# Low halves of the down-projection weights: a negative copy on ScalarE and an adding DMA from GpSimd in place of a VectorE subtraction

## The chip, the cores and the metric

The kernel runs on one core of one Trainium2 chip. The metric is the device time of one execution in microseconds (us). The core has five engines that are named here as the profile names them: PE (TensorE, with PEld for its weight loads), DVE (VectorE), ACT (ScalarE), POOL (GpSimd) and SP (SyncE, which issues most DMAs). Each runs its own list of instructions in order, and they meet only at semaphores.

## The reference

A decoder of two layers on 512 tokens with 1024 features, all in float32. A layer is a half-weighted feed-forward block, a mixer (differential attention beside a chunked gating unit), a cross-attention on 256 memory tokens, and a second half-weighted feed-forward block. There are therefore four feed-forward blocks (F = 0 to 3 below), and each computes

```python
h = h + 0.5 * swiglu(rms_norm(h, ffn_norm[i]), ffn_wgu[i], ffn_wd[i])

def swiglu(x, wgu, wd):
    gate, up = jnp.split(x @ wgu, 2, axis=-1)     # 1024 -> 2 x 2816
    return (jax.nn.silu(gate) * up) @ wd          # 2816 -> 1024, the down-projection
```

The change touches only how the weights `wd` of the four down-projections are prepared for TensorE.

## The kernel before, in words

**Two halves for each operand.** TensorE multiplies operands in a rounded 32-bit form (float32r). To keep float32 accuracy every operand is split: its high half is the value rounded to float32r, its low half is the value minus the high half. A product is then three matmuls, high by high, high by low and low by high (`product`, lines 2002 to 2006; in the rows the weights' low half is `wn_lo`).

**A feed-forward block.** The 2816 hidden features are 22 tiles of 128. Four of them are made by plain products (`whole_unit`, `third_unit`). The other 18 (`FAST`) are made by `fast_step`, which needs seven parts for each tile. The down-projection runs between these parts: the hidden tiles are cut into eight chunks c (two tiles each for c = 0 and 1, three tiles for c = 2 to 7, `chunk_tiles`), and a chunk has eight output tiles m. `first_chunk` does c = 0 before the fast steps; the loop over n = 0 to 18 at lines 2279 to 2290 does c = 1 to 6 in three gaps of each step; `last_chunk` does c = 7. From n = 4 on a chunk takes three steps (r = 0, 1, 2), and each step holds eight of its 24 products: in step r = 0 the gaps hold m = 0, then m = 1, then the first two products of m = 2.

**Pieces of the weights.** For a chunk the weights arrive by SP's DMAs as two units, DA and DB, into `raw`, a buffer of two slots. A unit is split into two pieces, so a chunk has pieces p = 0 to 3 (`piece`, `raw_quarter`), each of which serves two output tiles m = 2p and 2p+1. The last chunk has two pieces, and its second unit goes to `more_hi` and `more_lo` instead. That is 30 pieces for each block, 120 in all. A piece is 128 partitions by 768 elements (512 for c = 0 and 1). `wn_hi` and `wn_lo` hold two pieces at a time: piece p takes the place of piece p-2.

- ACT makes the high half (`down_round`, line 841; the copy is at line 849). It first waits until PE has done the output tiles that used the place (`d_done`).
- DVE makes the low half (`down_split`, line 1462; the subtraction is at line 1465).
- After piece 0 and 2 DVE increments `wn_ready`, on which PE waits before the first product of m = 0 and m = 4. After piece 1 and 3 it increments `w_split`. PE waits on that before m = 2 and m = 6, and SP waits on it before it loads the next unit into the slot of `raw`.

**Order of the work.** It is written out by hand for each engine. On ACT `down_round(c, 1)` and `down_round(c, 2)` stand in step r = 0, `down_round(c, 3)` in r = 1 and `down_round(c + 1, 0)` in r = 2 (lines 902 to 933); chunk 2's first piece is rounded at n = 4 (line 905), the last chunk's at lines 938 and 943. SP's order is `ffn_order` (line 73): the loads of DA and DB stand in one queue with the loads of the fast tiles (`sraw`), so a load that waits holds back those behind it. POOL has no work inside a block but one small power (`inverse_rms`) near its start, and the sums of squares (`stage_sums`) at its end, which start with a memset.

Of the kernel before, what the change touches and what calls it, by code (L numbers as in the profile page):

```python
# [27 lines left out]
UP1 = 0  # L28
# [80 lines left out]
def macaron_kernel(nc, x, mem, positions, ffn1_norm, ffn1_wgu, ffn1_wd, mix_norm, w_in,  # L109
# [12 lines left out]
    with ctx:  # L122
# [214 lines left out]
        wn_rounded = sem("wn_rounded")  # L337
        wn_ready = sem("wn_ready")
        d_done = sem("d_done")
        d_read = sem("d_read")  # L340
# [107 lines left out]
        def wn_no(F, n):  # L448
            return F * 16 + n

        def wn_rounded_no(F, n):
            return F * 32 + n
# [124 lines left out]
        def _(pool):  # L577
# [27 lines left out]
            def stage_sums(L, stage, stats_before):  # L605
# [5 lines left out]
                for m in range(KT):  # L611
                    if (L, stage, m) != (LAYERS - 1, 3, KT - 1):
                        add_square(tile_no(L, stage, m) - KT, sum_no(L, stage, m) - 1, m % 2)

            for L in range(0, LAYERS):
                inverse_rms(L * 4 + 1)
                stage_sums(L, 0, 1)
                inverse_rms(L * 4 + 2)
                pool.wait_ge(small_loaded, L * 64 + 64)
                pool.affine_select(out=wsr[:, :, :], in_=wsr[:, :, :], compare_op=ALU.is_ge, fill=0.0,  # L620
                                   base=0, pattern=[[0, HEADS], [-1, P]], channel_multiplier=1)\
                    .then_inc(ws_masked, 1)
# [23 lines left out]
        def _(act):  # L646
# [99 lines left out]
            def ffn(L, f, up, stage, rb_no, gain, next_gain, next_unit):  # L746
# [450 lines left out]
        def _(dve):  # L1197
# [124 lines left out]
            def ffn(L, f, up, stage, stat_no, next_gain, next_unit):  # L1322
# [132 lines left out]
                def third_split(half):  # L1455
                    u = up + FFN_AT["N", 3]
                    dve.wait_ge(wn_rounded, wn_rounded_no(F, 1 + half))
                    dve.tensor_tensor(out=n3_half(n3_lo, half), in0=n3_half(raw[:, u % 2, :], half),
                                      in1=n3_half(n3_hi, half).bitcast(f32), op=ALU.subtract)\
                       .then_inc((wn_ready, w_split)[half], 1)  # L1460
# [37 lines left out]
                if at_first:  # L1498
# [8 lines left out]
                    whole_gate(1)  # L1507
                    down_split(0, 0)
                    whole_scale(1)
                    whole_product(1)  # L1510
                    down_split(0, 1)
                    whole_low(1)
# [4 lines left out]
                    pair_low(3)  # L1517
                    down_split(0, 2)
                    whole_gate(2)
                    down_split(0, 3)  # L1520
                    whole_scale(2)
# [17 lines left out]
                    add_part(0, 6)  # L1539
                    down_split(1, 0)  # L1540
                    add_part(0, 7)
                    down_split(1, 1)
                else:
# [8 lines left out]
                    whole_gate(1)  # L1552
                    down_split(0, 0)
                    whole_scale(1)
                    whole_product(1)
                    down_split(0, 1)
                    whole_low(1)
# [3 lines left out]
                    pair_low(3)  # L1561
                    down_split(0, 2)
                    whole_gate(2)
                    down_split(0, 3)
                    whole_scale(2)
# [14 lines left out]
                    add_part(0, 3)  # L1580
                    down_split(1, 0)
                    add_part(0, 4)
                    down_split(1, 1)
                    add_part(0, 5)
# [3 lines left out]
                for n in range(FAST):  # L1588
# [6 lines left out]
                    if n == 4:  # L1595
                        down_split(c, 0)
                    if n >= 2:
# [13 lines left out]
                    if n == 0:  # L1611
# [3 lines left out]
                        add_gap(0, 1)  # L1615
                        down_split(1, 2)
                    elif n < 4:
                        form_sums(n + 1)
                        up1(n - 1)
                        add_gap(n, 0)  # L1620
                        if n == 1:
                            down_split(1, 3)
                        gate1(n - 1)
# [3 lines left out]
                    else:  # L1627
                        up1(n - 1)
                        add_gap(n, 0)
                        if n + 1 < FAST:  # L1630
                            form_sums(n + 1)
                        if r == 0:
                            down_split(c, 1)
                        if r == 2:
                            down_split(c + 1, 0)
# [3 lines left out]
                        if r == 0:  # L1639
                            down_split(c, 2)  # L1640
                        gate1(n - 1)
                        if r == 1:
                            down_split(c, 3)
                        up0(n - 1)
# [7 lines left out]
                add_gap(FAST, 1)  # L1652
                down_split(CHUNKS - 1, 0)
                dve.wait_ge(w_rounded, base + FFN_UNITS)
                u = up + FFN_UNITS - 1
                dve.tensor_tensor(out=more_lo[:, 0, :], in0=raw[:, u % 2, 0:1536], in1=more_hi[:, 0, :].bitcast(f32),
                                  op=ALU.subtract)
                gate1(FAST - 1)
# [3 lines left out]
                add_gap(FAST, 2)  # L1662
                down_split(CHUNKS - 1, 1)
                hid_low(fast_tile(FAST - 1), G[:, (FAST - 1) % 2, :])
# [336 lines left out]
        def _(pe):  # L2001
# [58 lines left out]
            def ffn(L, f, up, stage):  # L2060
# [63 lines left out]
                def first_chunk():  # L2124
                    pe.wait_ge(hid_ready, hid_no(F, 1))
                    for m in range(KT):
# [3 lines left out]
                        if m % 2 == 0:  # L2130
                            if p % 2 == 0:
                                pe.wait_ge(wn_ready, wn_no(F, 2 + p // 2))
                            else:
                                wait_split("DA" if p == 1 else "DB", 0)
# [7 lines left out]
                def gap(n, g):  # L2142
                    c, gaps = gap_products(n)
                    tiles = chunk_tiles(c)
                    for m, t in gaps[g]:
                        p = m // 2
                        if t == 0:
# [8 lines left out]
                            if m % 2 == 0:  # L2156
                                if p % 2 == 0:
                                    pe.wait_ge(wn_ready, wn_no(F, 2 + 2 * c + p // 2))
                                else:
                                    wait_split("DA" if p == 1 else "DB", c)  # L2160
# [8 lines left out]
                def last_chunk():  # L2169
# [11 lines left out]

                    pe.wait_ge(wn_ready, wn_no(F, 2 + 2 * c))
                    pe.wait_ge(u0_read, fast_no(F, FAST - 3))
# [484 lines left out]
```

## Time and profile before

| | |
|---|---|
| device time, median of 2 runs | 2100.7 us (2100.58 and 2100.82) |
| span of the profiled execution, first to last instruction | 2098.5 us |
| the time of its run beside the span | about 2.2 us more |
| mean granted clock of TensorE | 0.998 |
| PE busy | 2084.8 us, 99% |
| DVE busy | 1645.2 us, 78% |
| ACT busy | 986.8 us, 47% |
| POOL busy | 149.6 us, 7% |
| DMA, share of the 16 engines | 31.5% on SP's queue, 0.8% on ACT's, none on POOL's |

The span is the time from the first to the last instruction of one profiled execution; the device time of a run has a little around it. The busy share of PE is that of pipelined matmuls: each lasts longer (393 ns for 512 columns) than the distance to the next one. DVE's share is high but PE is the engine that is never without work.

### The profile page before, as it was taken

To read this page: it belongs to the slowest core of one execution; us is meant where nothing else is said; L and a number is where in the kernel's file an instruction comes from. 1 tells how busy PE (TensorE), PEld (TensorE's weight loads), DVE (VectorE), ACT (ScalarE), POOL (GpSimd) and SP (SyncE) were. 2 spreads that over 40 slices of the span, in tenths; PEclk is the share of its full clock that TensorE was granted. 3 is DMA by queue.
4 is the path that set the end of the run, shared out by engine and by line. 5 is a ranking of instruction groups with operands and counts; after the bars stand their busy time and mean duration, and the time that the engine had idled before them with its cause. 6 is when DMAs were issued, how large, how long until landed. Compare 5 with 4: busy or idle time off the path is not lost.

```text
span 2098.5 us, 32639 instructions
## 1 busy us (share of the span) xinstructions
PE 2084.8 (99%) x13143; PEld 1867.3 (89%) x13143; DVE 1645.2 (78%) x2460; ACT 986.8 (47%) x1491; POOL 149.6 (7%) x114
## 2 busy tenths in 40 slices
PE   9999999999999999999999999999999999999998
PEld 7999998889888889999889999988898888999997
DVE  7998886658654789888799988766686458898885
ACT  6444444446433544444454444343464345444442
POOL 0000003100120300000110000030002111000001
PEclk9999999999999999999999999999999999999999
DMA  6333323323231343332233333243233224333321
GB/s 197 101 112 99 103 86 113 124 81 101 96 106 41 92 129 107 118 100 91 75 116 116 106 111 106 66 142 99 81 102 104 77 66 135 91 111 103 100 85 56
DMA packets 268018, 212.14 MB, mean 101 GB/s; under 512 B 7422, under 2 KB 234332, under 8 KB 267868
## 3 DMA queue, kind: packets, MB, share of 16 engines
q1 hardware_dynamic: 264608, 205.55, 31.5%
q10 hardware_dynamic: 3260, 4.51, 0.8%
q8 instruction: 105, 1.72, 0.3%
q14 instruction: 45, 0.37, 0.1%
HBM read 207.93 MB, written 2.10 MB: 100 GB/s over the span
## 4 chain that ended last, share of the span: by engine, by line
PE 98%; ACT 1%; issue 0%; DVE 0%; POOL 0%; POOLq 0%; DVEq 0%; ACTq 0%
PE ps L2004 21%; PE ps L2005 20%; PE ps L2006 20%; PE ps L2220 11%; PE ps L2222 11%; PE ps L2221 11%; PE ps L2493 1%; PE ps L2451 0%; PE ps L2371 0%; PE ps L2561 0%; PE ps L2298 0%; PE ps L2498 0%; PE ps L2025 0%; PE ps L2018 0%; PE ps L2047 0%
## 5 line engine op out<-in xcount | busy, mean ns | idle before, releaser
L2005 PE MATMUL ps<-hid_lo,wn_hi 128*128 128x512 f32 x640 | 251.7, 393 | 0.0
L2004 PE MATMUL ps<-hid_hi,wn_hi 128*128 128x512 f32 x640 | 251.5, 393 | 0.0
L2006 PE MATMUL ps<-hid_hi,wn_lo 128*128 128x512 f32 x640 | 249.0, 389 | 0.0
L1473 DVE SCALAR_TENSOR_TENSOR h<-ps,h 128x512 f32<-128x512 f32 x224 | 153.0, 685 | 31.3 <-PE ps L2006 31.0
L668 ACT ACTIVATE w_hi<-raw 128x2048 fp32r<-128x2048 f32 x61 | 116.8, 1915 | 123.6 <-PE ps L2006 91.4
L2220 PE MATMUL ps<-t_hi,form_hi 128*128 128x256 f32 x576 | 159.6, 277 | 0.0
L2222 PE MATMUL ps<-t_hi,form_lo 128*128 128x256 f32 x576 | 159.6, 277 | 0.0
L2220 PE MATMUL ps<-hn_hi,form_hi 128*128 128x256 f32 x576 | 159.5, 277 | 0.0
L2222 PE MATMUL ps<-hn_hi,form_lo 128*128 128x256 f32 x576 | 159.4, 277 | 0.0
L2222 PE MATMUL ps<-t_hi,more_lo 128*128 128x256 f32 x576 | 159.3, 277 | 0.0
L2221 PE MATMUL ps<-t_lo,form_hi 128*128 128x256 f32 x576 | 159.2, 276 | 0.0
L2221 PE MATMUL ps<-hn_lo,form_hi 128*128 128x256 f32 x576 | 159.2, 276 | 0.0
L2220 PE MATMUL ps<-t_hi,more_hi 128*128 128x256 f32 x576 | 159.0, 276 | 0.0
L2221 PE MATMUL ps<-t_lo,more_hi 128*128 128x256 f32 x576 | 159.0, 276 | 0.0
L1203 DVE TENSOR_TENSOR w_lo<-raw,w_hi 128x2048 fp32r<-128x2048 f32 x49 | 114.3, 2333 | 48.8 <-ACT w_hi L668 48.7
L2004 PE MATMUL ps<-hn_hi,w_hi 128*128 128x512 f32 x376 | 147.8, 393 | 0.6 <-DVE w_lo L1275 0.5
L2006 PE MATMUL ps<-hn_hi,w_lo 128*128 128x512 f32 x376 | 146.6, 390 | 0.0
L2005 PE MATMUL ps<-hn_lo,w_hi 128*128 128x512 f32 x376 | 146.4, 389 | 0.0
L2006 PEld LDWEIGHTS ps<-hid_hi,wn_lo 128*128 128x128 f32 x640 | 120.3, 188 | 26.8
L597 POOL TENSOR_TENSOR sumsq<-sumsq,tmp 128x512 f32<-128x512 f32 x63 | 111.1, 1764 | 371.7 <-ACT tmp L679 366.1
L2004 PEld LDWEIGHTS ps<-hid_hi,wn_hi 128*128 128x128 f32 x640 | 120.1, 188 | 19.3
L2005 PEld LDWEIGHTS ps<-hid_lo,wn_hi 128*128 128x128 f32 x640 | 120.1, 188 | 16.4
(344 smaller groups left out, 5975.6 us busy)
## 6 DMA issues: line engine op xcount, KB each, us to landing
sraw<-in_ffn_wgu_dram SPq DMA_DIRECT2D x144, 512.0 KB, 4.9
raw<-in_ffn_wd_dram SPq DMA_DIRECT2D x48, 512.0 KB, 3.8
raw<-in_ffn_wd_dram SPq DMA_DIRECT2D x80, 256.0 KB, 4.1
raw<-in_w_in_dram SPq DMA_DIRECT2D x40, 512.0 KB, 4.4
raw<-in_cross_wkv_dram SPq DMA_DIRECT2D x32, 512.0 KB, 4.0
raw<-in_ffn_wgu_dram SPq DMA_DIRECT2D x30, 512.0 KB, 4.8
raw<-in_w_out_dram SPq DMA_DIRECT2D x16, 512.0 KB, 4.3
raw<-in_cross_wq_dram SPq DMA_DIRECT2D x16, 512.0 KB, 3.8
```

Source lines behind the costliest of these rows:

```text
L597: pool.tensor_tensor(out=sumsq[:, :], in0=sumsq[:, :], in1=tmp[:, m2, :], op=ALU.add)\
L668: act.activation(w_hi[:, s, :], raw[:, s, :], ACT.Copy).then_inc(w_rounded, 1)
L1203: dve.tensor_tensor(out=w_lo[:, s, 0:z], in0=raw[:, s, 0:z], in1=w_hi[:, s, 0:z].bitcast(f32), op=ALU.subtract).then_inc(w_split, 1)
L1473: dve.scalar_tensor_tensor(out=h[:, m, :], in0=ps[:, down_bank(c, m), :], scalar=0.5, in1=h[:, m, :], op0=ALU.mult, op1=ALU.add).then_inc( ...
L2004: pe.matmul(dst, a_hi, b_hi, start=start, stop=False)
L2005: pe.matmul(dst, a_hi, b_lo, start=False, stop=False)
L2006: return pe.matmul(dst, a_lo, b_hi, start=False, stop=stop)
L2220: pe.matmul(dst, a_hi, b_hi, start=start and k == 0, stop=False, skip_group_check=not start)
L2221: pe.matmul(dst, a_hi, b_lo, start=False, stop=False, skip_group_check=not start)
L2222: last = pe.matmul(dst, a_lo, b_hi, start=False, stop=k == 3, skip_group_check=not start)
L2493: pe.matmul(ps[:, 4 + 2 * b + br, 0:N], q_part[r, hd, q], k_part[r, hd, 0:N], start=n == 0, stop=False)
```

## The change

Each low half is now made in two steps. ACT writes the negative of the high half into the place of the low half, by a second copy with scale -1. POOL then issues a DMA that adds the raw weights to it, so the place holds raw minus high. POOL waits for the DMA's semaphore, and only then increments `wn_ready` or `w_split`, and only then goes on to its next piece. All `down_split` calls are taken out of DVE's list. The two pieces of the fourth plain unit keep their subtraction on DVE and signal the first of them by a semaphore of their own (`third_low`), and the split of the last unit into `more_lo` has one too (`last_low`), on which POOL waits before it increments `w_split` by 2. DVE waits on `w_split` before it splits the first unit of the next stage.

```diff
@@ pool (GpSimd)
+            def add_low(F, c, p):
+                u = (UP1 if F % 2 == 0 else UP2) + FFN_AT["DA" if p < 2 else "DB", c]
+                pool.wait_ge(wn_rounded, wn_rounded_no(F, 3 + 4 * c + p))
+                pool.dma_start(piece(wn_lo, hid_lo, c, p), raw_quarter(u, p, len(chunk_tiles(c))), accum_op=ALU.add)\
+                    .then_inc(low_added, 16)
+                pool.wait_ge(low_added, 16 * (F * 30 + 4 * c + p + 1))
+                if (c, p) == (0, 1):
+                    pool.wait_ge(w_split, unit_no(F // 2, u) + 2)
+                if (c, p) == (CHUNKS - 1, 1):
+                    pool.wait_ge(last_low, F + 1)
+                pool.sem_inc((wn_ready, w_split)[p % 2], 2 if (c, p) == (CHUNKS - 1, 1) else 1)
+
+            def down_lows(F):
+                for c in range(CHUNKS):
+                    for p in range(4 if c < CHUNKS - 1 else 2):
+                        add_low(F, c, p)
+
             for L in range(0, LAYERS):
                 inverse_rms(L * 4 + 1)
+                down_lows(2 * L)
                 stage_sums(L, 0, 1)
...
                 inverse_rms(L * 4 + 4)
+                down_lows(2 * L + 1)
                 stage_sums(L, 3, 4)
@@ act (ScalarE), down_round
-                    act.activation(piece(wn_hi, hid_hi, c, p), raw_quarter(u, p, len(chunk_tiles(c))), ACT.Copy)\
-                       .then_inc(wn_rounded, 1)
+                    act.activation(piece(wn_hi, hid_hi, c, p), raw_quarter(u, p, len(chunk_tiles(c))), ACT.Copy)
+                    act.activation(piece(wn_lo, hid_lo, c, p), raw_quarter(u, p, len(chunk_tiles(c))), ACT.Copy,
+                                   scale=-1.0).then_inc(wn_rounded, 1)
@@ dve (VectorE)
-                def down_split(c, p):
-                    u = up + FFN_AT["DA" if p < 2 else "DB", c]
-                    dve.wait_ge(wn_rounded, wn_rounded_no(F, 3 + 4 * c + p))
-                    dve.tensor_tensor(out=piece(wn_lo, hid_lo, c, p), in0=raw_quarter(u, p, len(chunk_tiles(c))),
-                                      in1=piece(wn_hi, hid_hi, c, p).bitcast(f32), op=ALU.subtract)\
-                       .then_inc((wn_ready, w_split)[p % 2], 2 if (c, p) == (CHUNKS - 1, 1) else 1)
...
+                dve.wait_ge(w_split, unit_no(L, next_unit) + 2)
                 split_unit(L, next_unit)
@@ pe (TensorE)
                 def third_unit():
-                    pe.wait_ge(wn_ready, wn_no(F, 1))
+                    pe.wait_ge(third_low, F + 1)
```

## Rows read from the trace of the kernel before

**Rows 1.** The page's head: span; busy time, share and instructions of each engine.
```profile
span 2098.5 us, 32639 instructions
PE 2084.8 (99%) x13143; PEld 1867.3 (89%) x13143; DVE 1645.2 (78%) x2460; ACT 986.8 (47%) x1491; POOL 149.6 (7%) x114
```

**Rows 2.** Chain of work that ended last: share of the span by engine.
```profile
PE 98%; ACT 1%; issue 0%; DVE 0%; POOL 0%; POOLq 0%; DVEq 0%; ACTq 0%
```

**Rows 3.** One chunk's three steps (F = 0): busy us by engine, clock, DMA share.
```profile
160.41:205.70 45.29, 45.29 (x325) 42.30 (x324) 39.95 (x58) 20.98 (x32) 0.00 (x0) 1.00 0.35 105
```

**Rows 4.** Groups by line: tiles, count, busy us, mean ns, idle before.
```profile
L1465 DVE TENSOR_TENSOR wn_lo<-raw,wn_hi 128x768 fp32r<-128x768 f32 (+1 forms) x116 | 102.8, 886 | 3.7 <-ACT wn_hi L849 3.6
L849 ACT ACTIVATE wn_hi<-raw 128x768 fp32r<-128x768 f32 (+1 forms) x116 | 91.1, 786 | 37.8 <-PE ps L2006 34.4 <-DMA raw<-in_ffn_wd_dram 3.4
```

**Rows 5.** Timeline (start us, us), last chunk of F = 0: ACT and PE.
```profile
321.28 0.85 ACT L849 ACTIVATE wn_hi<-raw 128x768 fp32r<-128x768 f32 x1 [1.73 <-PE ps L2006]
...
327.90 0.40 PE L2004 MATMUL ps<-hid_hi,wn_hi 128*128 128x512 f32 x1
...
329.54 0.85 ACT L849 ACTIVATE wn_hi<-raw 128x768 fp32r<-128x768 f32 x1 [1.06 <-PE ps L2006]
330.30 1.47 ACT L941 ACTIVATE more_hi<-raw 128x1536 fp32r<-128x1536 f32 x1
...
334.77 0.40 PE L2004 MATMUL ps<-hid_hi,wn_hi 128*128 128x512 f32 x1
...
336.42 0.85 ACT L849 ACTIVATE wn_hi<-raw 128x768 fp32r<-128x768 f32 x1 [0.64 <-PE ps L2006]
...
344.31 0.40 PE L2004 MATMUL ps<-hid_hi,more_hi 128*128 128x512 f32 x1
```

**Rows 6.** Timeline, chunk 1 of F = 0: ACT, PE.
```profile
68.30 1.14 ACT L849 ACTIVATE wn_hi<-raw 128x512 fp32r<-128x512 f32 x2
...
72.62 0.40 PE L2004 MATMUL ps<-hid_hi,wn_hi 128*128 128x512 f32 x1
```

**Rows 7.** Timeline: a square on ACT and the POOL addition that it releases.
```profile
343.89 0.61 ACT L679 ACTIVATE tmp<-h 128x512 f32<-128x512 f32 x1
...
344.59 3.00 POOL L597 TENSOR_TENSOR sumsq<-sumsq,tmp 128x512 f32<-128x512 f32 x2 [29.49 <-ACT tmp L679]
```

**Rows 8.** Timeline of SP's issues around the step of Rows 14.
```profile
170.95 0.88 SPq L513 DMA_DIRECT2D raw<-in_ffn_wd_dram  x2
176.71 0.99 SPq L525 DMA_DIRECT2D sraw<-in_ffn_wgu_dram  x2
```

**Rows 9.** DMA issues from 170 to 176 us: KB each, us to landing.
```profile
raw<-in_ffn_wd_dram SPq DMA_DIRECT2D x1, 256.0 KB, 4.0
```

**Rows 10.** Groups of POOL's instructions by line.
```profile
L635 POOL TENSOR_TENSOR rh<-rh,rs 128x4 f32<-128x4 f32 x8 | 1.6, 199 | 0.6
```

**Rows 11.** Timeline: one VectorE operation beside a POOL addition and alone.
```profile
714.76 4.31 POOL L597 TENSOR_TENSOR sumsq<-sumsq,tmp 128x512 f32<-128x512 f32 x2 [8.20 <-ACT tmp L679]
...
716.47 1.46 DVE L1332 TENSOR_TENSOR t_raw<-tb 128x256 f32<-128x256 f32 x1
...
720.19 0.42 DVE L1332 TENSOR_TENSOR t_raw<-tb 128x256 f32<-128x256 f32 x1
```

**Rows 12.** DMA issues on the page: KB each, median us to landing.
```profile
out_dram<-o_sb SPq DMA_DIRECT2D x8, 256.0 KB, 2.6
...
raw<-in_ffn_wgu_dram SPq DMA_DIRECT2D x8, 128.0 KB, 8.5
```

**Rows 13.** Timeline, step n = 4 of F = 0: ACT, PE.
```profile
116.13 0.83 ACT L849 ACTIVATE wn_hi<-raw 128x768 fp32r<-128x768 f32 x1
...
119.22 0.40 PE L2004 MATMUL ps<-hid_hi,wn_hi 128*128 128x512 f32 x1
```

**Rows 14.** Timeline, step r = 0 of chunk 3 of F = 0: ACT, PE.
```profile
168.44 0.84 ACT L849 ACTIVATE wn_hi<-raw 128x768 fp32r<-128x768 f32 x1
...
174.13 0.40 PE L2004 MATMUL ps<-hid_hi,wn_hi 128*128 128x512 f32 x1
```

More of the change, by code:

```diff
@@ L338, in macaron_kernel @@
         wn_ready = sem("wn_ready")
+        low_added = sem("low_added")
+        third_low = sem("third_low")
+        last_low = sem("last_low")
         d_done = sem("d_done")
@@ L448, in wn_no @@
         def wn_no(F, n):
-            return F * 16 + n
+            return F * 15 + n
         def wn_rounded_no(F, n):
@@ L1459, in third_split @@
                                       in1=n3_half(n3_hi, half).bitcast(f32), op=ALU.subtract)\
-                       .then_inc((wn_ready, w_split)[half], 1)
-                def down_split(c, p):
-                    u = up + FFN_AT["DA" if p < 2 else "DB", c]
-                    dve.wait_ge(wn_rounded, wn_rounded_no(F, 3 + 4 * c + p))
-                    dve.tensor_tensor(out=piece(wn_lo, hid_lo, c, p), in0=raw_quarter(u, p, len(chunk_tiles(c))),
-                                      in1=piece(wn_hi, hid_hi, c, p).bitcast(f32), op=ALU.subtract)\
-                       .then_inc((wn_ready, w_split)[p % 2], 2 if (c, p) == (CHUNKS - 1, 1) else 1)
+                       .then_inc((third_low, w_split)[half], 1)
                 def add_part(c, m):
@@ L1507, in ffn @@
                     whole_gate(1)
-                    down_split(0, 0)
                     whole_scale(1)
                     whole_product(1)
-                    down_split(0, 1)
                     whole_low(1)
@@ L1517, in ffn @@
                     pair_low(3)
-                    down_split(0, 2)
                     whole_gate(2)
-                    down_split(0, 3)
                     whole_scale(2)
@@ L1539, in ffn @@
                     add_part(0, 6)
-                    down_split(1, 0)
                     add_part(0, 7)
-                    down_split(1, 1)
                 else:
@@ L1552, in ffn @@
                     whole_gate(1)
-                    down_split(0, 0)
                     whole_scale(1)
                     whole_product(1)
-                    down_split(0, 1)
                     whole_low(1)
@@ L1561, in ffn @@
                     pair_low(3)
-                    down_split(0, 2)
                     whole_gate(2)
-                    down_split(0, 3)
                     whole_scale(2)
@@ L1580, in ffn @@
                     add_part(0, 3)
-                    down_split(1, 0)
                     add_part(0, 4)
-                    down_split(1, 1)
                     add_part(0, 5)
@@ L1594, in ffn @@
                         second_plain(n)
-                    if n == 4:
-                        down_split(c, 0)
                     if n >= 2:
@@ L1615, in ffn @@
                         add_gap(0, 1)
-                        down_split(1, 2)
                     elif n < 4:
@@ L1620, in ffn @@
                         add_gap(n, 0)
-                        if n == 1:
-                            down_split(1, 3)
                         gate1(n - 1)
@@ L1631, in ffn @@
                             form_sums(n + 1)
[L1632 to L1635, printed above, removed]
                         if n + 1 < FAST:
@@ L1638, in ffn @@
                         add_gap(n, 1)
-                        if r == 0:
-                            down_split(c, 2)
                         gate1(n - 1)
-                        if r == 1:
-                            down_split(c, 3)
                         up0(n - 1)
@@ L1652, in ffn @@
                 add_gap(FAST, 1)
-                down_split(CHUNKS - 1, 0)
                 dve.wait_ge(w_rounded, base + FFN_UNITS)
@@ L1656, in ffn @@
                 dve.tensor_tensor(out=more_lo[:, 0, :], in0=raw[:, u % 2, 0:1536], in1=more_hi[:, 0, :].bitcast(f32),
-                                  op=ALU.subtract)
+                                  op=ALU.subtract).then_inc(last_low, 1)
                 gate1(FAST - 1)
@@ L1662, in ffn @@
                 add_gap(FAST, 2)
-                down_split(CHUNKS - 1, 1)
                 hid_low(fast_tile(FAST - 1), G[:, (FAST - 1) % 2, :])
@@ L2131, in first_chunk @@
                             if p % 2 == 0:
-                                pe.wait_ge(wn_ready, wn_no(F, 2 + p // 2))
+                                pe.wait_ge(wn_ready, wn_no(F, 1 + p // 2))
                             else:
@@ L2157, in gap @@
                                 if p % 2 == 0:
-                                    pe.wait_ge(wn_ready, wn_no(F, 2 + 2 * c + p // 2))
+                                    pe.wait_ge(wn_ready, wn_no(F, 1 + 2 * c + p // 2))
                                 else:
@@ L2180, in one @@
                         return down_tile(down_bank(c, m), tiles[n], weights, n == 0, n == 2)
-                    pe.wait_ge(wn_ready, wn_no(F, 2 + 2 * c))
+                    pe.wait_ge(wn_ready, wn_no(F, 1 + 2 * c))
                     pe.wait_ge(u0_read, fast_no(F, FAST - 3))
```

## The prediction

> **What bounds the kernel now.** I read the head of the page first: PE is busy for 2084.8 of 2098.5 us, so 13.7 us is all the time in which it is not, start and end of the program included [rows 1]. The chain of work that ended last says the same: 98% of it is PE, and DVE has no share that shows [rows 2]. Then one chunk of the down-projection by windows: over three steps of the fast loop, 45.29 us, PE has no idle time at all, DVE is busy for 39.95 and ACT for 20.98 us, POOL not at all [rows 3]. The reader is to see two things. Nothing that shortens another engine's work can gain more than 13.7 us (0.7%). And as PE never waits in these stages, every wait that the change puts before a product comes through to the end in full. So the question is one of slack: how long before PE's first use is a piece ready, and how much later will it be?
>
> **What is removed.** 120 subtractions on DVE (30 pieces in each of four blocks), about 0.886 us each, some 106 us [rows 4]. They lie beside PE's work; I count the relief at nothing, with 13.7 us as the bound of a gain.
>
> **What is added on ACT.** 120 copies like the first one. A copy of 768 elements lasts 0.85 us, and the next instruction starts 0.76 us after it (329.54 to 330.30) [rows 5]; for 512 elements a pair takes 1.14 us [rows 6]. That is about 0.76 x 120 = 91 us on an engine that is busy for less than half of a chunk [rows 3]: the cover is ACT's idle time, and its later copies start at most 0.8 us later. I take nothing for it, except that the piece is complete on ACT only 0.76 us later: start + 0.76 + 0.85. If the cover were gone, the price would be those 0.76 us at each tight piece below.
>
> **What is added on POOL: the delay X.** X runs from the end of ACT's second copy to PE's start. It has the hand-over to POOL, the issue, the transfer, the hand-over back, and POOL's increment. Before, POOL issues no DMA, and nothing adds in a DMA, so X must be bounded.
> - Hand-over: a square ends at 344.50 and POOL starts at 344.59, 0.09 us [rows 7]. Three of them: 0.27.
> - Transfer: an add has to read the source (384 KB) and the old contents (384 KB). The nearest row with 768 KB is the load of a three-tile unit: two DMAs issued from 170.95 on, 0.44 us each [rows 8], the second landing 4.0 us after its issue [rows 9]: 0.44 + 4.0 = 4.44.
> - POOL's issue against SP's 0.44: a small POOL operation takes 0.20 [rows 10], a full addition 4.31 / 2 = 2.15 [rows 11], so -0.24 to +1.7. I take +0.5, an estimate nearer to the small operation, since no data pass through the engine.
>
> X = 0.27 + 4.44 + 0.5 = 5.2 us. The lower end is a DMA out of SBUF, 256 KB in 2.6 us [rows 12]: 2.6 - 0.24 + 0.27 = 2.6. The upper end is the slowest group of issues, 8.5 us [rows 12]: about 8.8. I take 5.2, as the 768 KB row is the nearest in bytes and stage.
>
> The Trainium skill, DMA: Bandwidth & Descriptors, section "Anatomy of one DMA — SWDGE (gpsimd) path", fits a DMA issued by GpSimd at about 2.0 us plus its bytes at 436 GB/s. For 393,216 bytes that is an estimate of 2.9 us, X about 3.2 with the hand-overs, and the sum below would be 16 us instead of 58. No row here shows such a DMA.
>
> **The slack of each piece** is PE's first use minus the end of ACT's second copy. Two bounds hold it short: ACT must wait for PE to free the place, and its list puts the copy where it is.
> - Chunk 2, piece 0 (step n = 4): ACT starts at 116.13, would end at 117.74, PE needs it at 119.22 [rows 13]. Slack 1.48.
> - Piece 1 of chunks 2 to 6, five in a block: 168.44 + 1.61 = 170.05 against 174.13 [rows 14]. Slack 4.08.
> - Last chunk: a product of three matmuls takes 0.68 us (14 of them from 334.77 to 344.31 [rows 5]). Its piece 1 is rounded at 336.42 and ready on ACT at 338.03; PE needs it six products after 334.77, at 338.86. Slack 0.83. Its piece 0: 331.15 against 336.13, slack 4.98. Chunk 6, piece 3: 322.89 against two products after 327.90, 329.26, slack 6.37 [rows 5].
> - Chunk 1, piece 0, in F = 0 alone, where these copies come late: 69.44 against 72.62 [rows 6], slack 3.18.
> - The others have a step or most of one (15.1 us, a third of 45.29 [rows 3]) between the freed place and the use.
>
> **The sum** for a delay X, each term only where it is positive: 4 x [(X - 1.48) + 5 (X - 4.08) + (X - 0.83) + (X - 4.98) + (X - 6.37)] + (X - 3.18). For X = 5.2: 4 x (3.72 + 5.60 + 4.37 + 0.22) + 2.02 = 57.7 us. The waits do not overlap: after each, PE's releases and with them all later copies move along. The profiled execution has a span of 2098.5 us [rows 1] and its runs took some 2.2 us more, 2100.7 in the median; on that, 2100.7 + 57.7 = **2158 us**.
>
> **What moves with it.** POOL takes the pieces one at a time, each held until the one before has landed; they come about 11 us apart (45.29 / 4), so an X of 5.2 leaves POOL free. Behind the last piece of a block stand the memset and the sums of squares; the first addition starts at 344.59 [rows 7], and the last piece would be done by 338.03 + 5.2 = 343.2, so nothing is late. On SP, piece 1 now releases its slot of `raw` later: the load at 170.95 moves to about 175.2. The load behind it in the queue goes at 176.71 [rows 8], so it is not pushed. In chunk 1 of F = 0 two pieces come from ACT together [rows 6] and POOL does them in turn, so the second releases its slot about 2X after the first copy; the fast tile's load behind it is late then, and would be the next thing to show. I count it at nothing for X near 5. The last piece's increment also gates the next stage's first load and DVE's split of it, but PE is late by nearly the same time.
>
> **Rivals.**
> 1. The add is as cheap as a short transfer. For it: stores of 256 KB land in 2.6 us [rows 12], and the load that stood beside the tight piece of a step (170.95 [rows 8]) now comes after the add. Against it: the add must read twice. At X = 2.6 only the two shortest slacks are passed: 4 x (1.12 + 1.77) = 12 us, 2112. It decides below X = 4.69, where the sum is 42 us (2%): no change that can be told. This is the case that ends on the other side, and the Trainium skill's fit above belongs to it. Chance 0.36.
> 2. The add is longer than its traffic. One way: POOL's building of the DMA and DVE's two-input operations get in each other's way. A DVE operation of 0.42 us took 1.46 while POOL added [rows 11], and DVE is busy for 39.95 of 45.29 us of a chunk [rows 3]. One more 1.04 us in X gives 6.24 and 2193; at the upper end, X = 8.8, the sum is 4 x (7.32 + 23.6 + 7.97 + 3.82 + 2.43) + 5.6 = 186 and the time 2287. Chance 0.16. The Trainium skill, SBUF — State Buffer, section "Who interferes with whom", has a VectorE operation with two SBUF inputs contend only with a GpSimd instruction that reads SBUF, and infers that building descriptors needs the write interface. By that, the 1.04 us falls away and X stays at 5.2; rows 11 show only the reading case.
> 3. DVE's freed time helps PE: at best 2087 us, all 13.7 us back. The chain has nothing for it, and even that gain is within 2%. Chance 0.02, left for something unseen.
>
> **How the numbers follow.** My forecast, X from 4.7 to 6.2 (2143 to 2191), has 0.46. A change of 2% is about what a measurement of this kernel can tell from none; 42 us is reached at X = 4.69. So slower by over 2% is 0.46 + 0.16 = 0.62, within 2% is 0.36, faster 0.02. The range reaches from rival 1's lower end, 2112, to X = 8 in rival 2: 4 x (6.52 + 19.6 + 7.17 + 3.02 + 1.63) + 4.8 = 157, 2257. Some 0.08 of rival 2 lies above and a little of rivals 1 and 3 below. For slower alone, 2143 to 2257.
>
> **What would show it.** In the profile of the changed kernel PE's waits should name POOL before products with `wn_lo`: in each block one long one in the last chunk (about 4.4 us), one at n = 4 (3.7), five of about 1.1 us in r = 0 steps; some 28 in all, and one in chunk 1 of F = 0. DVE's busy time should fall by about 106 us and ACT's rise by about 91. From ACT's second copy to PE's start should be 5.2 us. If these waits are missing and the time moves by under 20 us, the add is short (rival 1). If waits also come before pieces 2 and 3 of every chunk, it is over 8 us. If PE waits elsewhere, on `sraw` or on ACT's later copies, the sum was made at the wrong places.

## Result: 3.6% slower, and the profile after

The changed kernel takes 2176.15 us in the median of two runs (2173.91 and 2178.39) against 2100.7 before, a ratio of 1.0359 (95% interval 1.0329 to 1.0389). The forecast was 2158, with a range of 2112 to 2257. The profiled span is 2172.2 us, 73.7 more than before.

The head of the page after. [rows 1] answers to it.

```profile
span 2172.2 us, 32878 instructions
PE 2105.5 (97%) x13143; PEld 1878.5 (86%) x13143; DVE 1556.4 (72%) x2340; ACT 1065.8 (49%) x1611; POOL 300.4 (14%) x234
```

PE has the same 13143 matmuls. Its idle time went from 13.7 to 66.7 us (2172.2 - 2105.5), which is 53.0 of the 73.7; the other 20.7 us are in its busy time. Most of them are matmuls that became longer behind long stalls (8.0 and 5.9 us, below); and at each of some 30 stalls PE's next start slips by 0.16 us more than the idle time shows. DVE's busy time fell by 88.8 us, ACT's rose by 79.0. That is less than the 106 and 91 of the prediction only because busy time counts the moment once in which two instructions of an engine overlap (the second copy below starts at 180.22, the first ends at 180.33). Added up one by one, DVE's instructions lost 105.4 us and ACT's gained 92.4.

PE's waits after: engine and line, what was waited for, us in total, times, the longest.

```profile
PE ps L1994 <- POOLq L628: 28.4, 25, 4.6
PE ps L1994 <- issue: 21.7, 5, 5.4
PE ps L2022 <- POOL rb L589: 2.8, 1, 2.8
PE ps L2210 <- DVE U L1419: 2.4, 1, 2.4
```

L628 is POOL's increment behind the adding DMA, L1994 the first matmul of a product. The row with "issue" is, by its places, the same wait under another name: four of its five stand ahead of chunk 2's first product (the one at 127.95 below among them), the fifth, 0.62 us, ahead of chunk 1's in F = 0. The third row is at the program's start and is no part of this. The fourth was not in the sum: it is met again below.

Step r = 0 of chunk 3 of F = 0 (timeline: start, us; in brackets the idle time and what ended it), which answers to [rows 14]:

```profile
179.49 0.84 ACT L871 ACTIVATE wn_hi<-raw 128x768 fp32r<-128x768 f32 x1
180.22 0.84 ACT L872 ACTIVATE wn_lo<-raw 128x768 fp32r<-128x768 f32 x1
...
181.35 1.27 POOL L621 DMA_DIRECT2D wn_lo<-raw  x1 [13.85 <-ACT wn_lo L872]
...
185.90 0.47 PE L1994 MATMUL ps<-hid_hi,wn_hi 128*128 128x512 f32 x1 [0.56 <-POOLq L628]
```

From the end of ACT's second copy (180.22 + 0.84 = 181.06) to PE's start are 4.84 us. That is the delay X; the prediction had 5.2. The hand-over to POOL is 0.29 and POOL's issue 1.27. Step n = 4 of F = 0, which answers to [rows 13]:

```profile
119.50 0.83 ACT L871 ACTIVATE wn_hi<-raw 128x768 fp32r<-128x768 f32 x1
120.23 0.83 ACT L872 ACTIVATE wn_lo<-raw 128x768 fp32r<-128x768 f32 x1
...
121.36 1.26 POOL L621 DMA_DIRECT2D wn_lo<-raw  x1 [27.20 <-ACT wn_lo L872]
...
127.95 0.76 PE L1994 MATMUL ps<-hid_hi,wn_hi 128*128 128x512 f32 x1 [5.19 <-issue]
128.51 0.63 PE L1995 MATMUL ps<-hid_lo,wn_hi 128*128 128x512 f32 x1
128.94 0.63 PE L1996 MATMUL ps<-hid_hi,wn_lo 128*128 128x512 f32 x1
```

Here X is 127.95 - 121.06 = 6.89 us, and the matmuls behind the stall last 0.63 us instead of 0.40, at a distance of 0.43 instead of 0.23. The stretch from 118 to 129 us: what the DMA engines moved in 40 equal slices (0.275 us each) and the DMA issues (KB each, us to landing); after them the same of the whole execution from the page (medians):

```profile
GB/s 30 0 0 0 0 0 0 0 0 0 0 0 6 112 89 225 324 302 281 322 341 345 339 315 277 344 291 203 205 197 194 205 197 123 8 0 0 0 0 0
...
sraw<-in_ffn_wgu_dram SPq DMA_DIRECT2D x2, 512.0 KB, 4.3
wn_lo<-raw POOLq DMA_DIRECT2D x1, 384.0 KB, 6.4
```

```profile
sraw<-in_ffn_wgu_dram SPq DMA_DIRECT2D x144, 512.0 KB, 6.4
wn_lo<-raw POOLq DMA_DIRECT2D x88, 384.0 KB, 4.4
```

The add at n = 4 lands 2.0 us later than the median add, and 1 MB for a fast tile is ahead of it. SP issues that load just before POOL issues the add at 121.36:

```profile
120.50 0.99 SPq L528 DMA_DIRECT2D sraw<-in_ffn_wgu_dram  x2
```

The two hardly share the DMA engines: the add's first packet starts at 125.14, the load's last at 125.52, and the rate falls from about 300 GB/s to about 200 there.

Laying the start times of the same products of both kernels side by side gives where PE falls behind, against the terms of the prediction:

| place | predicted | measured |
|---|---|---|
| chunk 2, piece 0 (n = 4), four stalls | 14.9 | 21.9 |
| slower matmuls behind them | 0 | 8.0 |
| piece 1 of chunks 2 to 6, twenty stalls | 22.4 | 17.5 |
| last chunk, with slower matmuls behind its stalls | 18.4 | 22.7 |
| chunk 1, piece 0, F = 0 | 2.0 | 0.9 |
| late load of a fast tile, F = 0 | 0 | 2.7 |
| sum | 57.7 | 73.7 |

Of the 22.7 us in the last chunk about 5.9 are slower matmuls behind the stalls of F = 1 to 3 (3.7 to 4.6 us of idle time each); in F = 0 there are two stalls, 1.0 and 2.4 us, and no slower matmuls behind them.

### The profile page after: what moved, and what is told of

It is laid out like the page before. It is cut to its first block, busy times and chain, and to the rows that moved or that the text cites. A ratio compares the mean times of both kernels' runs of the same rounds, so it can differ in the third digit from the quotient of the medians.

```text
span 2172.2 us, 32878 instructions
## 1 busy us (share of the span) xinstructions
PE 2105.5 (97%) x13143; PEld 1878.5 (86%) x13143; DVE 1556.4 (72%) x2340; ACT 1065.8 (49%) x1611; POOL 300.4 (14%) x234
## 4 chain that ended last, share of the span: by engine, by line
PE 83%; DMA 7%; ACT 4%; issue 3%; DVE 2%; SPq 0%; POOLq 0%; POOL 0%; DVEq 0%; ACTq 0%
PE ps L1994 19%; PE ps L1995 18%; PE ps L1996 18%; PE ps L2210 8%; PE ps L2212 8%; PE ps L2211 8%; DMA wn_lo<-raw 6%; ACT wn_lo L872 1%; ACT wn_hi L871 1%; PE ps L2483 1%; DMA raw<-in_ffn_wd_dram 1%; DMA raw<-in_ffn_wgu_dram 0%; PE ps L2441 0%; DMA sraw<-in_ffn_wgu_dram 0%; PE ps L2361 0%
## 5 line engine op out<-in xcount | busy, mean ns | idle before, releaser
L1994 PE MATMUL ps<-hid_hi,wn_hi 128*128 128x512 f32 x640 | 259.1, 405 | 50.1 <-POOLq L628 28.4
L621 POOL DMA_DIRECT2D wn_lo<-raw x116 | 145.8, 1257 | 1121.8 <-ACT wn_lo L872 971.4
L1995 PE MATMUL ps<-hid_lo,wn_hi 128*128 128x512 f32 x640 | 256.3, 401 | 0.0
L1996 PE MATMUL ps<-hid_hi,wn_lo 128*128 128x512 f32 x640 | 253.4, 396 | 0.0
L1994 PEld LDWEIGHTS ps<-hid_hi,wn_hi 128*128 128x128 f32 x640 | 122.9, 192 | 76.0 <-issue 38.8
L1994 PE MATMUL ps<-hn_hi,w_hi 128*128 128x512 f32 x376 | 147.8, 393 | 0.7 <-DVE w_lo L1298 0.5
```

The lines of the kernel that those rows point to most:

```text
L621: pool.dma_start(piece(wn_lo, hid_lo, c, p), raw_quarter(u, p, len(chunk_tiles(c))), accum_op=ALU.add)\
L1994: pe.matmul(dst, a_hi, b_hi, start=start, stop=False)
L1995: pe.matmul(dst, a_hi, b_lo, start=False, stop=False)
L1996: return pe.matmul(dst, a_lo, b_hi, start=False, stop=stop)
```

## Experiments

The theory of the waits says: the time is PE's waits for the few pieces whose add lands after their slack, and what follows from these waits on the clock. The rivals put it on the copies (A), on the number of copies and DMAs wherever they stand (B), or expect DVE's freed time to be worth something (C). Each was timed beside runs of the kernel before on the same chip, which took 2100.3 to 2100.4 us in the median; the ratios are to these. The changed kernel itself was timed only twice, 2173.91 and 2178.39, so a difference to its 2176.15 is good to 2 or 3 us.

### The copies alone

```diff
 (kernel before, down_round on ACT)
-                    act.activation(piece(wn_hi, ...), raw_quarter(...), ACT.Copy).then_inc(wn_rounded, 1)
+                    act.activation(piece(wn_hi, ...), raw_quarter(...), ACT.Copy)
+                    act.activation(piece(wn_lo, ...), raw_quarter(...), ACT.Copy, scale=-1.0).then_inc(wn_rounded, 1)
```

> The kernel before with ScalarE's 120 negative copies alone: VectorE still subtracts, after the second copy, and writes over it. Theory of the waits (the 75 us are PE waiting for pieces whose adding DMA lands later than their slack, and the slower clock after the long ones): a piece is ready on ScalarE 0.76 us later and VectorE's subtraction needs about 0.9 us more, which passes only the slack of 0.83 us in the last chunk; 0 to 5 us, 2101 to 2106. Rival A (the copies themselves cost, by ScalarE coming late everywhere): the twenty stalls of 0.7 to 1.2 us at piece 1 of chunks 2 to 6 are already here, +15 to +25 us, 2116 or more.

Measured: 2103.26 us, ratio 1.0014 (1.0004 to 1.0023). The copies cost 3 us of the 75. ACT's idle time was their cover, as the prediction had it; rival A falls (at piece 1 of chunks 2 to 6 PE falls behind by nothing).

### Three, eight and ten pieces back on DVE

```diff
+ON_DVE = ((2, 0), (7, 0), (7, 1))      # then with (2, 1) ... (6, 1), then with (1, 0), (1, 1)
...
 (add_low, POOL)
+                if (c, p) in ON_DVE:
+                    return
 (down_round, ACT: one copy for these; down_split on DVE at its old places in the list)
```

> The changed kernel, but pieces (2,0), (7,0) and (7,1) of each block, 12 of 120, go back to one copy and VectorE's subtraction. Theory of the waits: the stalls at n = 4 (21.9 us and 8.0 us of slower matmuls behind them) and in the last chunk (22.7 us) go, the twenty at piece 1 (17.5 us) and those in chunk 1 of F = 0 (0.9 and 2.7 us) stay: about 2176 - 53 = 2123. Rival B (the cost lies in the number of copies and DMAs, through traffic or contention, wherever they stand): 12 of 120 give back a tenth of 75 us, 2168.

> As the run with three pieces, and piece 1 of chunks 2 to 6 goes back to VectorE too: 32 of 120 pieces subtracted, 88 added by DMA. Theory of the waits: only chunk 1 of F = 0 is left, 0.9 and 2.7 us: about 2104, no difference from before that can be measured. Rival B: 32 of 120 give back 20 us, 2156. Rival C (VectorE's freed time is worth something once the waits are gone): under 2100, 2087 at the least.

> As the run with eight pieces of each block on VectorE, and pieces 0 and 1 of chunk 1 too (40 of 120 subtracted, 80 added by DMA). Theory: in F = 0 these two pieces come from ScalarE together, GpSimd does them in turn, the second frees its slot of raw late, and the fast tile's load behind it in SyncE's queue is late; the wait of 2.0 us for U at n = 2 of F = 0 and the 0.6 us ahead of chunk 1 go: 2.6 us under the run with eight, 2106, within 0.3% of before. Rival: the wait at n = 2 has another cause (ScalarE's second copies) and stays, 2109. Rival C (VectorE's freed time is worth something): under 2100.

Measured: 2125.95 us (ratio 1.0125, 1.0110 to 1.0140), 2108.88 (1.0037, 1.0024 to 1.0050) and 2103.30 (1.0013, 1.0004 to 1.0022). Twelve of 120 pieces are worth 50.2 us, another twenty 17.1, the last eight 5.6. PE's waits with eight pieces on DVE:

```profile
PE ps L2238 <- DVE U L1432: 2.0, 1, 2.0
PE ps L2022 <- DVE wn_lo L1503: 1.5, 4, 0.6
...
PE ps L2022 <- issue: 0.6, 1, 0.6
```

With ten, the first and the third row are gone. 80 of the 120 adding DMAs are still there then, and with them the time is that of the copies alone (2103.3 each). So an adding DMA at a piece with slack costs nothing that shows, and rival B falls. Rival C falls too: 80 subtractions fewer on DVE, and the kernel is no faster than before.

The wait for U at n = 2 of F = 0, with eight pieces on DVE, then with ten (ACT, timeline):

```profile
86.16 1.06 ACT L830 ACTIVATE form_hi<-sraw 128x1024 fp32r<-128x1024 f32 x1 [3.75 <-DMA sraw<-in_ffn_wgu_dram]
...
90.43 1.06 ACT L836 ACTIVATE form_hi<-sums 128x1024 fp32r<-128x1024 f32 x1 [2.67 <-DVE sums L1467]
```

```profile
85.76 1.06 ACT L836 ACTIVATE form_hi<-sums 128x1024 fp32r<-128x1024 f32 x1 [0.98 <-PE ps L2248]
```

With eight, ACT waits 3.75 us for the fast tile's load, and its next rounding (L836) starts at 90.43; with ten, that starts at 85.76 and waits for PE. This fits the chain that the prediction named and counted at nothing: POOL does the two pieces of chunk 1 in turn, the slot of `raw` comes free late, and the load behind it in SP's queue is late. ACT's second copies are not the cause: with all of them in place, in the copies alone and in the run with a copying DMA below, PE falls behind by nothing at n = 2. The kernel with eight had been 5 us above its expectation; the two pieces of chunk 1 were worth 5.6 us in the medians, where the two waits show 2.6. In the profiled executions (2105.97 and 2102.20 us) the difference is 3.8 us, and all of it has come about by n = 2 of F = 0; the rest of the 5.6 lies within the spread of the five times with eight, 2105.97 to 2109.57.

### Later issue

```diff
+                for n in range(8):
+                    pool.memset(scratch[:, n:n + 1], 0.0).then_inc(delayed, 1)
+                pool.wait_ge(delayed, 8 * (F * 30 + 4 * c + p + 1))
                 pool.dma_start(piece(wn_lo, hid_lo, c, p), ..., accum_op=ALU.add)
```

> The changed kernel with eight one-column memsets on GpSimd ahead of each adding DMA, so that each is issued about 0.9 us later. Theory of the waits: every piece whose wait shows gets it in full: eight in each of four blocks (piece 0 of chunk 2, piece 1 of chunks 2 to 6, two in the last chunk) and one in chunk 1 of F = 0, 33 x 0.9 = +30 us, about 2206. Rival B: nothing is added in traffic and GpSimd is idle for over 1100 us between pieces, so the time stays within 5 us of 2176.

Measured: 2189.51 us, 13.4 more than the changed kernel, neither 30 nor under 5. POOL's group of memsets shows why (count, then busy us and mean ns):

```profile
L624 POOL MEMSET scratch<- 128x1 f32 x960 | 39.2, 110 | 1086.9 <-ACT wn_lo L877 945.5 <-DMA wn_lo<-raw 131.0 <-POOLq L633 7.7
```

The memsets overlap: 39.2 / 120 = 0.33 us for eight, not 0.9. The stalls at piece 1, mostly 0.55 to 0.6 us before, are mostly 0.92 to 1.0 now, so the delay is 0.40 us; 33 x 0.40 would be 13.2. The size of the delay was misjudged, not what it does: PE's waits for POOL grew from 50.1 us (28.4 + 21.7 above) to 61.5:

```profile
PE ps L1999 <- POOLq L633: 37.8, 24, 5.1
PE ps L1999 <- issue: 23.7, 5, 6.4
```

The twenty at piece 1 got the delay in full. Elsewhere it is less even, so that the sum comes near 33 x 0.40 is in part luck: at n = 4 two of the four stalls hardly grew (5.24 us in F = 0 after 5.19), where the run with the load held, below, shows that something other than the issue sets the landing.

### High halves first

```diff
+                    for _, t in gaps[g]:                        # wait: only ACT's second copy
+                        highs(down_bank(c, m), tiles[t], wn_hi[:, a:a + P], t == 0)
+                    (wait for the low half)
+                    for _, t in gaps[g]:
+                        low(down_bank(c, m), tiles[t], wn_lo[:, a:a + P], t == 2)
```

> The changed kernel, but at the short pieces (piece 0 of chunk 2, piece 1 of chunks 2 to 6, both pieces of the last chunk) TensorE first does the matmuls that need the high half alone and waits for the low half only after them. Theory of the waits: slack grows by four matmuls of 0.23 us at piece 1 (0.92 us, more than its stalls of 0.6 in most), by six at n = 4 (1.4), by eight in the last chunk (1.8): 17 + 4 x 1.4 + 4 x 1.8 = 30 us less, about 2146. Rival B (the cost lies in the number of DMAs and copies): the same work is done, 2176.

Measured: 2143.72 us (ratio 1.0207, 1.0192 to 1.0222), 32.4 less. Of the twenty waits at piece 1 one is left, of 0.25 us; those at n = 4 are 3.8 to 4.1 us and those in the last chunk 1.9 to 2.8.

```profile
PE ps L2138 <- POOLq L628: 24.4, 9, 4.1
```

The same 120 DMAs land in the same median time, 4.4 us; only the place of PE's wait moved. So the gain is slack, and rival B falls again.

### A filled stall

```diff
+                                for _ in range(20):             # 10 ahead of the last chunk's second piece
+                                    pe.matmul(ps[:, bank, :], hn_hi[:, 0, 0:P], hid_hi[:, hid_slot(t), :], start=True, stop=True)
                                 pe.wait_ge(wn_ready, ...)
```

> The changed kernel with 20 matmuls of no use ahead of the wait at n = 4 and 10 ahead of the wait for the last chunk's second piece, written to a bank that the next product starts anew: they fill about 4.6 and 2.3 us of the stalls. Theory: the slower matmuls behind the long stalls (8 us in all at n = 4, some 3 to 4 us in the last chunk) come from a granted clock that falls in a stall, so they go: about 2165, with a granted clock of 1.00 behind the stalls. Rival: the slow stretch has another cause (operands that come late, traffic), the time stays at 2176 or rises by what of the filling passes the stalls.

Measured: 2165.77 us (ratio 1.0311, 1.0294 to 1.0329), 10.4 less, with 120 matmuls more. Windows of 4 us behind the stalls at n = 4 of F = 0 and 1, of the changed kernel and then of this one (busy us of PE, PEld, DVE, ACT, POOL; granted clock; DMA share; GB/s):

```profile
127.95:131.95 4.00, 4.00 (x14) 3.29 (x15) 0.32 (x1) 0.00 (x0) 0.00 (x0) 0.64 0.02 4
839.39:843.39 4.00, 4.00 (x10) 3.13 (x11) 0.00 (x0) 0.00 (x0) 0.00 (x0) 0.50 0.02 4
```

```profile
129.50:133.50 4.00, 3.98 (x25) 3.61 (x26) 1.61 (x2) 0.23 (x1) 0.00 (x0) 1.00 0.01 4
841.40:845.40 4.00, 3.96 (x25) 3.56 (x26) 1.57 (x2) 0.19 (x1) 0.00 (x0) 1.00 0.00 0
```

PE is busy in both. In the changed kernel the mean granted clock is 0.50 to 0.64 there, that is 1.2 GHz for all or most of the window, and 10 to 14 matmuls fit in; with the stall filled it stays at 2.4 GHz and 25 fit in. The wait itself is no shorter: in F = 0 the filling lasts 4.72 us and 0.87 us of idle time follow. So the slower matmuls come from the clock, which falls after PE stood still for 5 us. Place by place the profiled execution of this run is 6.4 us shorter at n = 4 and 3.9 in the last chunk.

### The load held

```diff
 (ffn_loads, SP)
                             sp.wait_ge(s_split, fast_no(F, i - 2))
+                        if i == 6:
+                            sp.wait_ge(low_added, 16 * (F * 30 + 4 * 2 + 1))
```

> The changed kernel, but SyncE issues the load of fast tile 6 (1 MB in two DMAs) only when the adding DMA of chunk 2's first piece has landed; before, it is issued about 1 us ahead of that DMA. Theory: the add at n = 4 takes 6.4 us instead of 4.9 because this load is ahead of it; held back, it lands in 4.9, the four stalls fall from 5.3 to 3.8 us, 6 us less, 2170. Rival: the add is longer there for another reason; landing and stall stay, 2176. If the load is then late for its own use, waits on the fast tile's buffer appear instead.

Measured: 2167.37 us (ratio 1.0322, 1.0307 to 1.0338), 8.8 less. The DMA issues around n = 4 of F = 0, and PE behind the stall:

```profile
sraw<-in_ffn_wgu_dram SPq DMA_DIRECT2D x2, 512.0 KB, 4.3
wn_lo<-raw POOLq DMA_DIRECT2D x1, 384.0 KB, 4.4
```

```profile
126.40 0.77 PE L1996 MATMUL ps<-hid_hi,wn_hi 128*128 128x512 f32 x1 [3.12 <-issue]
126.96 0.63 PE L1997 MATMUL ps<-hid_lo,wn_hi 128*128 128x512 f32 x1
```

The add lands in 4.4 us instead of 6.4, and the four stalls are 3.1 us instead of 5.2 to 5.4: 4 x 2.2 = 8.8. The prediction's term here was 3.72, so without the load in its way it would have been somewhat too large (PE's start slips by 3.3 us). The load is not late for its own use. That the medians differ by 8.8 us too is in part luck: the profiled execution, the slowest of the four at 2170.50 us, is only 3.4 us under that of the changed kernel. The stalls at n = 4 are 8.7 us less in it, but other places are slower, two of them by the clock: behind the 2.3 us wait for U in F = 0 and the 2.5 us stall in the last chunk of F = 0 the matmuls ran at 1.2 GHz, where the changed kernel's profiled execution kept 2.4 GHz behind waits of 2.4 us at both places.

### A copy in place of the add

```diff
-                pool.dma_start(piece(wn_lo, hid_lo, c, p), raw_quarter(...), accum_op=ALU.add)
+                pool.dma_start(piece(wn_lo, hid_lo, c, p), raw_quarter(...))
```

> The changed kernel with a plain copying DMA in place of the adding one: the subtraction is left out, the low half then holds the raw weights. Theory of the prediction (an add reads twice, so its transfer is that of 768 KB): the landing of 4.4 us in the median falls by about 1 us; the twenty stalls at piece 1 go and the other thirteen fall by 1 us: 17 + 13 = 30 us less, 2146. Rival D (the addition costs nothing beside a copy, the 4.4 us are the fixed cost of a DMA from GpSimd and its bytes): the landing stays and the time is within 3 us of 2176.

Measured: 2143.51 us (ratio 1.0206, 1.0191 to 1.0222), 32.6 less. POOL's issues and the landing (medians):

```profile
L621 POOL DMA_DIRECT2D wn_lo<-raw x116 | 88.6, 764 | 1165.7 <-ACT wn_lo L872 1093.7 <-DMA wn_lo<-raw 43.8 <-issue 20.7
```

```profile
wn_lo<-raw POOLq DMA_DIRECT2D x88, 384.0 KB, 2.9
```

The landing falls from 4.4 to 2.9 us. 0.5 of the 1.5 us is POOL's issue (764 ns against 1257 for the add). The rest is the transfer. Of the 32.6 us, the twenty stalls at piece 1 give 17 (one of 0.3 us is left) and the last chunk 9.6. At n = 4 the stalls are still 4.5 to 4.7 us: there the copy, too, is behind the load of 1 MB (the issues from 118 to 126 us).

```profile
wn_lo<-raw POOLq DMA_DIRECT2D x1, 384.0 KB, 5.9
```

For the rates, one DMA alone in its stretch, cut into 40 equal slices: the add of the changed kernel from 352.5 to 358 us (0.14 us a slice), then the copy from 176 to 181 us (0.125 us a slice; behind it another load begins).

```profile
GB/s 0 0 0 0 0 0 0 0 0 0 0 0 0 0 0 0 22 156 201 209 186 201 209 194 194 209 194 194 209 194 194 97 0 0 0 0 0 0 0 0
DMA packets 400, 0.39 MB, mean 72 GB/s; under 512 B 16, under 2 KB 400, under 8 KB 400
```

```profile
GB/s 0 0 0 0 0 0 0 0 0 0 0 0 0 0 0 139 377 401 393 393 401 410 393 222 17 0 0 0 0 0 0 0 0 0 0 66 197 229 229 180
```

The same 0.39 MB go at about 200 GB/s with the add and at about 393 without, in some 2.0 and 1.0 us: twice the time. The Trainium skill, Collectives: The Full Stack, section "The bandwidth ceiling: the fold count and why AG ≠ RS ≠ AR", says of the adding step of a collective that not the addition but the second source read costs, and gives a ratio of 1.93 between copying and adding. The ratio here, 393 / 200 = 1.97, agrees; the run shows that the addition doubles the time of the transfer, and does not tell the second read from the addition itself.

### Both cures, all pieces still added by DMA

```diff
 (the edits of "high halves first" and of "the load held" together)
```

> All 120 pieces still added by DMA; high halves first at the short pieces and the load of fast tile 6 held until the add at n = 4 has landed. Theory of the waits: the two gains are at the same stalls only at n = 4, whose stall goes from 3.9 us to about 1.7 and loses the slower matmuls behind it: 4 x 2.2 and up to 4 x 1.2 us less than the run with the high halves first (2143.7), 2130 to 2135. Rival (the held load only moves the contention, and its own use waits): 2143 or more.

Measured: 2129.21 us (ratio 1.0145, 1.0129 to 1.0160), 14.5 less than with the high halves first alone, slightly more than expected and within the spread of its four times (2126.0 to 2134.1). The stall at n = 4 of F = 0 is 1.68 us, and behind it the clock stays at 2.4 GHz:

```profile
127.90 0.96 PE L2140 MATMUL ps<-hid_hi,wn_lo 128*128 128x512 f32 x3 [1.68 <-POOLq L630]
```

```profile
127.90:131.90 4.00, 4.00 (x29) 3.82 (x30) 3.42 (x6) 1.58 (x3) 0.00 (x0) 1.00 0.73 203
```

No kernel here is faster than the one before: the nearest are the copies alone and the one with ten pieces on DVE, both at 2103.3.

## Why the prediction was right, and where its sizes were off

**What bounds the kernel.** Right. PE was never idle, so the waits came through: issuing each add 0.40 us later made 13.4 us, and DVE's relief gave nothing.

**The copies on ACT.** Counted at nothing; alone they cost 3 us.

**The delay X.** 5.2 predicted, 4.84 measured at an undisturbed piece. Its main thought bears out: an add's transfer takes twice a copy's, 2.0 us for 1.0, as if 768 KB were moved. The parts were not right: POOL's issue is 1.27 us where the prediction had 0.44 + 0.5, and from the end of the issue to PE's start are 3.28 us, where it had 4.0 and hand-overs. That these errors nearly cancel, and X comes out within 0.36, is luck.

**POOL free between pieces.** The prediction had the pieces 11 us apart. That is only their mean: pieces 1 and 2 both come in step r = 0, and POOL issues the second 4.9 us after the first, when that one has landed (the first is the one at 181.35 above):

```profile
186.28 1.25 POOL L621 DMA_DIRECT2D wn_lo<-raw  x1 [3.66 <-DMA wn_lo<-raw]
```

ACT's second copy for piece 2 ends at 184.27, so POOL is 2 us late for it. That cost nothing, as piece 2 has most of a step of slack.

**Rival 1, the short transfer.** Wrong for the add, and exactly what a copy does. The fit in the Trainium skill (DMA: Bandwidth & Descriptors, "Anatomy of one DMA — SWDGE (gpsimd) path") made 2.9 us, an estimate; the copying DMA landed in 2.9 us, and in the last chunk of F = 0 its X was 3.24 us, where the prediction had 3.2. The add landed in 4.4. So here the rule held for the copy and not for the add, for which the row of 768 KB was the better guide. The time that the prediction gave for this X did not come out: 16 us over before were forecast and 43 measured (2143.5), as the sum had neither the load ahead of the DMA at n = 4 nor the slower clock behind the stalls.

**Rival 2, POOL's building against DVE.** No sign of it. DVE beside the issue of 181.35 to 182.62 us, in the changed kernel:

```profile
182.04 1.23 DVE L1465 TENSOR_TENSOR form_lo<-sums,form_hi 128x1024 fp32r<-128x1024 f32 x1 [0.94 <-ACT form_hi L826]
```

The same operation took 1.22 us before the change, at 170.84, with POOL idle. All 72 of them, before and after:

```profile
L1442 DVE TENSOR_TENSOR form_lo<-sums,form_hi 128x1024 fp32r<-128x1024 f32 x72 | 88.0, 1222 | 22.8 <-ACT form_hi L804 22.8
```

```profile
L1465 DVE TENSOR_TENSOR form_lo<-sums,form_hi 128x1024 fp32r<-128x1024 f32 x72 | 88.1, 1223 | 64.1 <-ACT form_hi L826 64.1
```

And the 105.4 us that DVE's instructions lost in all are those of the 120 subtractions, 105.5: no other operation of DVE became longer. The Trainium skill, SBUF — State Buffer, "Who interferes with whom", would have no contention here, and these rows agree.

**The mis-sized terms.** The forecast was 18 us too low, 2158 for 2176. Three things were left at nothing, and the runs give their sizes:
- At n = 4 the add is behind a load of 1 MB: 2.2 us in each of four stalls, 8.8 us (the load held). The prediction moved loads behind the adds and did not look for one that stands ahead of one.
- The clock behind long stalls: 8.0 us at n = 4 and about 5.9 in the last chunk by the side-by-side, 10.4 taken away by the filled stall. The prediction priced a wait at its length.
- The late load of the fast tile in F = 0: 2.7 us by the side-by-side; with pieces 0 and 1 of chunk 1 on DVE it goes. It was named as the next thing to show.

Together these are some 25 us. Against them, the waits themselves were priced some 9 us too high: piece 1 of chunks 2 to 6 cost 17.5 us instead of 22.4, as X was 0.36 shorter there, and n = 4 without the load, the last chunk without the clock and chunk 1 were 1 to 2 us less each. So the forecast is right in its mechanism and its places, but that it came within 18 us is in part luck.

The twenty are not alike: sixteen have 0.53 to 0.63 us of idle time, four 0.86 to 0.97. In three of the four the add lands in 4.7 us instead of 4.3 to 4.4, and beside its data lies one packet of the kind that the profile calls instruction, which lies beside none of the other seventeen. That this packet is the cause was not tried.

**Places and signs.** PE's long waits stand where the prediction put them: n = 4, piece 1 of chunks 2 to 6, the last chunk, and chunk 1 in F = 0. Its 3.7 us at n = 4 were 5.4 to 5.5 by PE's starts (5.2 to 5.4 of idle time), its 1.1 us at piece 1 mostly 0.7 to 0.8 (0.53 to 0.63 of idle time).

## What to carry to other kernels

Where one engine is never idle, price a slower producer by slack, piece by piece: 80 of 120 slow adds were free here, and 12 cost two thirds of the loss. A long wait of TensorE costs more than its length, since the matmuls behind it run at the lower clock: here all of 3 us and more did, those of 0.5 to 1.7 us did not. An adding DMA from GpSimd took 4.4 us for 384 KB where a copy took 2.9, so work that is moved to it needs about 5 us of slack at each use, more where a large load is issued just ahead of it.

## What was not expected of the hardware

- GpSimd's issue of an adding DMA is busy for 1257 ns in the mean, of a copying one for 764.
- The adding DMA moves 384 KB at about 200 GB/s with all DMA engines busy, a copy at about 393.
- After PE stood still for 5.19 us its clock was 0.64 in the next 4 us, and after 5.29 us 0.50; after 3.12 us (the load held) the matmuls were at 0.63 us again, and after 1.68 us the clock was 1.00. Between about 1.8 and 2.8 us both occur: behind the same wait of 2.3 to 2.4 us for U at n = 2 of F = 0 the clock stayed at 2.4 GHz in the profiled executions of the changed kernel, of three pieces on DVE and of high halves first, and fell to 1.2 GHz in those of the later issue, the filled stall, the load held and both cures.
- An add of 384 KB that POOL issued 0.86 us behind a load of 1 MB moved its first packet 3.8 us after its issue, as the load ended, and landed in 6.4 us; a copy in that place landed in 5.9.
